# Prompt attention: value blocks between the turnings, zero-padded compressed values, and GpSimd for one weighting per unit

### What is the reference?

```python
s_c = jnp.einsum('bgrqd,bgcd->bgrqc', qh, kc) * scale + tab[:, :, rel_bucket(d_c)]
p_c = masked_softmax(s_c, d_c >= 0)
o_c = jnp.einsum('bgrqc,bgcd->bgrqd', p_c, vc)
...
o_s = jnp.einsum('bgrqk,bgqkd->bgrqd', p_s, vs)
...
o_w = jnp.einsum('bgrqk,bkgd->bgrqd', p_w, vw)
o = g[0] * o_c + g[1] * o_s + g[2] * o_w
```

### What does the change do?

The selected values of a unit move from behind the second turning to the place between the two turnings of the next unit, ahead of its window values. The turned tiles of branch 0 get a second buffer (`FX`, in space that lies over a buffer of another stage). The compressed values, so far four copies of 32 rows used with a 32-row tile of TensorE, become four zero-padded blocks of 128 rows. From unit 8 on, GpSimd does the weighting of a unit's last tile (branch 1, group 1), released by VectorE's reciprocal.

```diff
+        over_x = ExitStack()
+        FX = sb("FX", [P, HK * HT], F32, over_x)
+        over_x.close()
         FACX = sb("FACX", [P, HK * HT], F32R)
...
-            nc.gpsimd.memset(VCP[:, :], 0.0).then_inc(pool_prep, 1)
+            nc.gpsimd.memset(VCP[:, :, :], 0.0).then_inc(pool_prep, 1)
...
+            for u in range(POOL_U, NU):
+                r, t = step(u)
+                k = xslot(u, 3)
+                x = X[k][:, 0:(t + 1) * P]
+                pool.wait_ge(pn_ready, 4 * u + 3)
+                nc.gpsimd.tensor_scalar(x, x, WGT[:, k:k + 1], GN[:, 2, r + REP, t:t + 1], ALU.mult, ALU.mult).then_inc(pn_pool, 1)
...
-                    pe.wait_ge(pn_ready, 4 * u + 2 * br + g + 1)
+                    if on_pool(u, 2 * br + g):
+                        pe.wait_ge(pn_pool, u - POOL_U + 1)
+                    else:
+                        pe.wait_ge(pn_ready, 4 * u + 2 * br + g + 1 + (br == 1 and u >= POOL_U))
...
-                        nc.tensor.matmul(out[64 * g:64 * g + 64], VCP[32 * t:32 * t + 32, g * DH:(g + 1) * DH],
-                                         PTC[32 * t:32 * t + 32, REP * g + r, :], start=True, stop=False,
-                                         tile_position=(32 * t, 64 * g))
+                        nc.tensor.matmul(out[64 * g:64 * g + 64], VCP[:, t, g * DH:(g + 1) * DH], PTC[:, REP * g + r, :],
+                                         start=True, stop=False)
...
-                                              PT[br][:, g, k * P:(k + 1) * P], start=False, stop=(br == 1 and k == t))
+                                              PT[pt_slot(u, br)][:, g, k * P:(k + 1) * P], start=False, stop=(br == 1 and k == t))
...
                 if u > 1:
+                    values(u - 2, 0)
                     values(u - 2, 1)
                 if u:
                     turn(u - 1, 1)
-                if u:
-                    values(u - 1, 0)
                 if u + 1 < NU:
                     scores(u + 1, 0)
                     scores(u + 1, 1)
                 sample_cmp_pe(pe, u - 1)
+            values(NU - 1, 0)
             values(NU - 1, 1)
...
-                nc.scalar.activation(VCP[32 * t:32 * t + CP, :], ps[0:CP, 6, 0:P], ACT.Copy)
+                nc.scalar.activation(VCP[32 * t:32 * t + CP, t, :], ps[0:CP, 6, 0:P], ACT.Copy)
...
-                nc.vector.reciprocal(WGT[:, k0:k0 + 2], SUM[:, k0:k0 + 2])
+                rc = nc.vector.reciprocal(WGT[:, k0:k0 + 2], SUM[:, k0:k0 + 2])
+                if on_pool(u, 2 * br + 1):
+                    rc.then_inc(pn_ready, 1)
                 nc.vector.drain()
                 for g in range(NG):
+                    if on_pool(u, 2 * br + g):
+                        continue
...
+        VCP = v1["K1"][:, 2 * PAST + 2 * WIN:2 * PAST + 2 * WIN + 512].rearrange("p (t n) -> p t n", t=4)
...
-        PT = [v.rearrange("p (g n) -> p g n", g=NG) for v in (v4["PT"], v1["PCX"])]
+        PT = [v.rearrange("p (g n) -> p g n", g=NG) for v in (v4["PT"], v1["PCX"], FX[:, 0:2 * 512])]
...
+        BV, POOL_U = MU[:, 560:562], 8
...
+        def on_pool(u, i):
+            return u >= POOL_U and i == 3
+
+        def pt_slot(u, br):
+            return 1 if br else 2 * (u % 2)
...
-            if u:
-                eng.wait_ge(av_done, 2 * (u - 1) + br + 1)
+            if br and u:
+                eng.wait_ge(av_done, 2 * (u - 1) + 2)
+            elif not br and u > 1:
+                eng.wait_ge(av_done, 2 * (u - 2) + 1)
```

More of the change, by code:

```diff
@@ L224, in build @@
         x_t = sem("x_t")
-        ada_ready = sem("ada_ready")
         bt_ready = sem("bt_ready")
@@ L1792, in scale2_evac @@
             ada_fold(2)
-        S1 = [("QT", 15 * T), ("NAT", 5 * 768), ("VCN", NB * P), ("KCS", 512), ("KCP", 64), ("VCP", P),
+        S1 = [("QT", 15 * T), ("NAT", 5 * 768), ("VCN", NB * P), ("KCS", 512), ("KCP", 64), ("gap0", P),
               ("QB", 512), ("WPL", 512), ("PX", 1584), ("gap", 16),
@@ L2673, in build @@
         VCN = v1["VCN"].rearrange("p (b n) -> p b n", b=NB)
-        KCS, KCP, VCP = v1["KCS"], v1["KCP"], v1["VCP"]
+        KCS, KCP = v1["KCS"], v1["KCP"]
+        VCP = v1["K1"][:, 2 * PAST + 2 * WIN:2 * PAST + 2 * WIN + 512].rearrange("p (t n) -> p t n", t=4)
         GN = v1["GN"].rearrange("p (c h t) -> p c h t", c=3, h=NH)
@@ L2696, in build @@
         WC = MU[:, 112:144].rearrange("p (h t) -> p h t", h=NH)
-        BV = MU[:, 560:562]
+        BV, POOL_U = MU[:, 560:562], 8
         GD = nc.dram_tensor("gate_dram", [3, NB, NH, NI], F32, kind="Internal").ap()
@@ L2758, in build @@
         gd_out, gr_in, vnw_in = sem("gd_out"), sem("gr_in"), sem("vnw_in")
-        pn_ready = sem("pn_ready")
+        pn_ready, pn_pool = sem("pn_ready"), sem("pn_pool")
         s_mm = sem("s_mm")
@@ L2939, in pt_evac @@
             eng.wait_ge(t_done, 2 * u + br + 1)
-            if u:
-                eng.wait_ge(av_done, 2 * (u - 1) + br + 1)
+            if br and u:
+                eng.wait_ge(av_done, 2 * (u - 1) + 2)
+            elif not br and u > 1:
+                eng.wait_ge(av_done, 2 * (u - 2) + 1)
             if eng is nc.scalar:
-                nc.scalar.activation(PT[br][:, :, 0:n], ps[:, 4:6, 0:n], ACT.Copy).then_inc(pt_a, 1)
+                nc.scalar.activation(PT[pt_slot(u, br)][:, :, 0:n], ps[:, 4:6, 0:n], ACT.Copy).then_inc(pt_a, 1)
             else:
-                nc.vector.tensor_copy(PT[br][:, :, 0:n], ps[:, 4:6, 0:n]).then_inc(pt_d, 1)
+                nc.vector.tensor_copy(PT[pt_slot(u, br)][:, :, 0:n], ps[:, 4:6, 0:n]).then_inc(pt_d, 1)
         def o_evac(act, r):
```

### What does the profiler show before the change?

How to read it: one execution, slowest core, us unless ns; L and a number is a source line. 1 busy time by engine, 2 the same in 40 slices (tenths; PEclk the granted TensorE clock), 3 DMA queues, 4 the chain that set the end, 5 groups by cost and what they waited for, 6 DMA issues and landing times.

```text
span 1260.1 us, 25031 instructions
## 1 busy us (share of the span) xinstructions
PE 1220.3 (97%) x9304; PEld 1090.7 (87%) x9304; DVE 800.9 (64%) x1460; ACT 572.1 (45%) x1015; POOL 192.7 (15%) x379
## 2 busy tenths in 40 slices
PE   5999999999999999999999998999999999999997
PEld 3899999999999998998556667999999999978775
DVE  2787778742323366242578866588988888733466
ACT  3365555532211135252466655146555666523443
POOL 3000000000000036642292061031000000041000
PEclk9999999999999999999989999989999999999999
DMA  9835555556332235768352064623333323394564
GB/s 295 278 105 183 163 176 170 172 174 207 127 119 77 85 100 123 168 167 250 85 126 60 2 202 119 214 93 98 101 101 92 97 87 92 108 290 128 160 188 127
DMA packets 222195, 179.88 MB, mean 143 GB/s; under 512 B 48136, under 2 KB 199480, under 8 KB 222025
## 3 DMA queue, kind: packets, MB, share of 16 engines
q1 hardware_dynamic: 215201, 160.28, 43.5%
q0 software_dynamic: 6896, 18.35, 4.9%
HBM read 169.47 MB, written 13.35 MB: 145 GB/s over the span
## 4 chain that ended last, share of the span: by engine, by line
PE 88%; DVE 5%; ACT 3%; DMA 2%; issue 1%; DVEq 1%; SPq 0%; POOL 0%; ACTq 0%; POOLq 0%
PE ps L1500 30%; PE ps L367 26%; PE ps L1101 9%; PE ps L326 3%; PE ps L2990 2%; PE ps L2165 2%; PE ps L1656 2%; PE ps L2182 1%; PE ps L2978 1%; DMA RAW<-in_w_ffn_out_dram 1%; PE ps L309 1%; PE ps L2155 1%; PE ps L2274 1%; PE ps L1708 1%; PE ps L447 1%
## 5 line engine op out<-in xcount | busy, mean ns | idle before, releaser
L1500 PE MATMUL ps<-UH,WH 128*128 128x288 f32 x512 | 152.2, 297 | 0.9 <-DVE RS L1588 0.9
L1500 PE MATMUL ps<-UH,WL 128*128 128x288 f32 x512 | 150.9, 295 | 0.0
L1500 PE MATMUL ps<-UL,WH 128*128 128x288 f32 x512 | 150.7, 294 | 0.0
L1500 PE MATMUL ps<-TB,WH 128*128 128x288 f32 x736 | 148.7, 294 | 0.0
L286 DVE TENSOR_TENSOR WL<-RAW,WH 128x1024 fp32r<-128x1024 f32 x61 | 75.7, 1243 | 113.5 <-ACT WH L282 111.4
L282 ACT ACTIVATE WH<-RAW 128x1024 fp32r<-128x1024 f32 x61 | 64.3, 1055 | 142.0 <-PE ps L367 128.7
L1500 PEld LDWEIGHTS ps<-TB,WH 128*128 128x128 f32 x736 | 118.1, 188 | 0.0
L1448 DVE TENSOR_TENSOR WL<-RAW,WH 128x512 fp32r<-128x512 f32 x144 | 98.9, 687 | 28.7 <-ACT WH L1443 28.7
L1500 PE MATMUL ps<-TB,WL 128*128 128x288 f32 x368 | 108.7, 295 | 0.0
L367 PE MATMUL ps<-UH,WH 128*128 128x288 f32 x480 | 103.7, 297 | 1.6 <-DVE WL L286 1.6
L1443 ACT ACTIVATE WH<-RAW 128x512 fp32r<-128x512 f32 x144 | 90.3, 627 | 28.7 <-PE ps L1500 23.5
(11 more groups left out here) (458 smaller groups left out, 2724.8 us busy)
## 6 DMA issues: line engine op xcount, KB each, us to landing
AW<-in_w_ada_dram SPq DMA_DIRECT2D x42, 512.0 KB, 4.5
RAW<-in_w_ffn_in_dram SPq DMA_DIRECT2D x72, 256.0 KB, 2.9
RAW<-in_w_ffn_out_dram SPq DMA_DIRECT2D x36, 512.0 KB, 3.9
RAW<-in_w_ffn_in_dram SPq DMA_DIRECT2D x34, 512.0 KB, 3.9
AR<-in_w_ffn_in_dram SPq DMA_DIRECT2D x18, 512.0 KB, 3.8
AR<-in_w_ada_dram SPq DMA_DIRECT2D x7, 1024.0 KB, 11.4
RAW<-in_w_ffn_out_dram SPq DMA_DIRECT2D x16, 448.0 KB, 3.7
AR<-in_w_ada_dram SPq DMA_DIRECT2D x14, 512.0 KB, 6.2
```

The lines of the kernel that those rows point to most:

```text
L1500: mm = nc.tensor.matmul(acc(bank), W[g % 4][:, k * P:(k + 1) * P], R[:, k, :], start=(k == 0 and z == 0 and i in (0, 1, 3)), stop=(k == HK ...
```

### How long did it take before?

| what | before |
|---|---|
| time, median of 3 runs (lowest to highest) | 1262.13 us (1261.64 to 1263.24) |
| span of the profiled execution | 1260.1 us |
| TensorE matmul busy | 1220.3 us, 97% |
| VectorE / ScalarE / GpSimd busy | 800.9 / 572.1 / 192.7 us |
| chain that ended last | PE 88%, DVE 5%, ACT 3%, DMA 2% |

### What happened to the run time?

The edit hardly moved the run time (+0.31%).

The changed kernel took 1266.31 us (median of 12 runs, 1264.36 to 1269.89); the kernel before, run beside it, 1262.40 us (12 runs). The ratio is 1.0031 with a 95% interval of 1.0022 to 1.0040: 3.9 us slower, and outside the predicted range.

The account below looks back on a forecast made before the run. The prediction took TensorE's order of work to bound the prompt attention. Gains of 1.7, 1.6 and 0.5 us less 2.5 us of added waits made 1.3 us less: 1260.8 us, range 1257.0 to 1264.0.

Parts of the forecast that it names:

- The limit: Prompt attention, 81 us: TensorE busy 75.1 us, VectorE 65.9 us, so TensorE's order of work limits; only some 6 us idle.
- The gain at the second turnings: Second turnings of four-tile units wait 3.3 us over four times; a second value block there saves about 1.7 us.
- The gain by joining the blocks and dropping the narrow tile: Value matmuls on TensorE: fewer starts, each costing some 0.2 us, save 0.1 us per unit, 1.6 us in all.
- GpSimd, put at 0.5 us: Last eight units: GpSimd takes roughly 0.4 us from VectorE in each, but VectorE mostly waits there; 0.5 us gain counted.
- The added wait: Four three-tile units, behind the second turning: TensorE newly waits about 0.5 to 0.9 us each for copy and weighting, about 2.5 us.
- The way to the other side: Sample tokens' VectorE work uncovered, about 1 us in each of three units, and GpSimd's tile late: about 1264.5 us.

### Why was the prediction wrong?

A unit is one attention head and one tile of 128 queries. TensorE turns its two branches one after the other (first and second turning) in the same two banks, and VectorE weights a branch before it is turned. The first turning of a unit follows the second turning of the unit before.

The main cause: the change moved a value block away from a place where TensorE has to wait anyway. Behind a unit's second turning VectorE copies the turned tiles out and only then, next in its list, weights the tile that the next first turning needs; the block had filled that time. Without it TensorE waited 11.55 us ahead of the first turnings of units 1 to 15, where it had waited 1.06 us. With that order alone put back the kernel took 1262.21 us instead of 1266.31 us; two kernels that differ in nothing but the order took 77.21 and 82.26 us for the stage, the prompt attention from its first turning on, and 1261.80 and 1265.73 us in all.

Point by point:

- The limit. It was said that TensorE's order of work bounds the stage, with some 6 us idle. This held for the kernel before only. After, TensorE and VectorE wait for each other in turn, and the chain of turning, copy, weighting and turning bounds much of the stage.
- The gain at the second turnings, put at 1.7 us for three four-tile units: the total came out, 4.58 us before and 2.83 us after, but in part by luck. The three waits counted on went from 0.74 us each to 0.45, 0.31 and 0.31 us, 1.15 us in all; another 0.65 us came from unit 3, a one-tile unit that was not in the sum.
- The gain by joining the blocks and dropping the narrow tile, put at 0.1 us per unit: too small, and waits ate it. The values of a four-tile unit took 0.36, 1.03 and 1.02 us in three blocks before and run in 2.12 us as one after, 0.29 us less; but TensorE then stands still ahead of the next first turning. With the zero-padded values alone, in the old order, four compressed matmuls took 0.27 us instead of 0.36 us, and the stretch from the first turning of unit 4 to the end of the stage gained 0.8 us over twelve units.
- GpSimd, put at 0.5 us: 0.1 us with the new order and 0.3 us with the old one (60.46 to 60.37 us and 55.44 to 55.12 us for that stretch, single traces); the times show no gain. It takes a weighting from VectorE ahead of second turnings, while the waits are ahead of the first ones.
- The added wait, put at 2.5 us: this is the step that failed. The mechanism was the one named, and for the units it was counted for the size was nearly right: behind the four three-tile units (2, 6, 10 and 14 wait) it measured 0.98 + 0.48 + 0.69 + 1.06 = 3.2 us. But it was counted for one kind of unit out of four and put at nothing for the others, without a reason. Behind four-tile units ScalarE does the copy, and it stands in ScalarE's list behind three exponentials of the next unit: 0.54 + 1.48 + 1.02 + 1.02 = 4.1 us ahead of units 1, 5, 9 and 13; in three of them that copy is what ended last, and at unit 5 it was VectorE's weighting. Behind two-tile units it is 1.64 + 0 + 0 + 1.37 = 3.0 us, behind one-tile units 0.21 + 0 + 1.06 = 1.3 us. Together 11.55 us, of which 1.06 us had been there: 10.5 us added where 2.5 us was counted.
- The way to the other side, put at 1264.5 us, laid the loss to the sample tokens' work on VectorE, about 1 us in each of three units, and to a late GpSimd tile. The first half holds for a part: units 3, 5 and 12 come right behind such work and wait 1.64, 1.48 and 1.06 us, together 4.2 us where it was 0.6 us. The other 7.4 us have no such work ahead; units 13 to 15 wait 1.0 to 1.4 us each without it. GpSimd was not the cause: without it the kernel took 1265.73 us, and no wait of a turning is put down to it.

A unit's wait is not yet a loss of the stage. In the two kernels that differ in nothing but the order, units 0 to 3 took 21.77 us in the old order and 21.80 us in the new one, so their waits were made up for; the loss is from unit 4 on. There the time of TensorE, counted from each start to the next, closes on the 4.1 us by which the changed kernel is longer than before: its idle time ahead of turnings went from 3.64 to 9.73 us, 6.1 us more, and the value matmuls took 18.84 us instead of 21.74 us, 2.9 us less, although some 0.5 us of unit 3's now fall into the stretch. The scores took 0.5 us more, the sample tokens' pieces 0.3 us and the turnings 0.1 us; what lengthened the scores was not followed up.

That the chain and not the blocks was the matter was tested directly: with one weighting moved ahead of the copy in VectorE's list, and the blocks left where the change has them, the kernel took 1261.89 us. The Trainium skill, page PSUM — Partial Sum Buffer, section "Engine vs sequencer instructions", says that the queues of ScalarE, VectorE and GpSimd are strictly first in, first out. The trace agrees: in the changed kernel VectorE stood idle 1.83 us in front of one copy, with the weighting next in its list, though the two exponentials that this weighting needs had ended more than 1 us before the copy began.

### What carries over to other kernels?

Before work is taken out from between two instructions of the busiest engine, follow the chain that runs beside it on the other engines: here the second turning of a three-tile unit and the next first turning stayed 2.6 us apart with the block and without it, so the block had been free where it stood. Do that sum for every size and every engine of the loop, since who does the copy and what stands ahead of it in that engine's list changes with the unit: three kinds of unit out of four were left out here, and 2.5 us became 10.5 us. And where an engine idles in front of an instruction that waits, look at what stands behind it in its list: moving one weighting ahead of the copy was worth 4.9 us of a stage of 82.4 us, and brought the kernel back to the time of before, not below it.

### What did the runs show of the hardware?

GpSimd's weighting took 1.02, 0.85, 0.67 and 0.47 us (means) for 512, 384, 256 and 128 columns, where VectorE's took 0.55, 0.48, 0.41 and 0.34 us in the same stretch of the same profile: nearly twice as long at 512 columns. The Trainium skill, page GPSIMD Engine Reference, section "8. Key points", puts VectorE at about twice GpSimd's speed for elementwise work, and the trace agrees with 1.9 at 512 columns; at 128 columns it has 1.4.

The granted clock (levels of 1.2 and 2.4 GHz, given as a mean over a window) fell in a different place from profile to profile although TensorE had waited nearly alike ahead of it. Before the stage TensorE idled for 0.83 us and then 1.11 us ahead of the first two turnings in the profile of before; its eight-matmul second turning then took 1.97 us, and the granted clock at 645 to 655 us was 0.66. The profile of after has waits of 0.80 and 1.11 us there, that turning took 1.09 us, and the granted clock was 1.00. In the profile of after the clock fell later: 52 matmuls for the sample tokens, at about 780 us, took 4.85 us where they took 3.21 us before. These two falls cost 0.9 us in eight matmuls and 1.6 us in 52, so the stretches that are compared are those at the full clock in both traces.
